# Initial conv with its short convolution in pieces, C copies ahead of tanh, an early C pair in later passes, last stores in two queues

### What is the reference?

```python
D_MODEL, SEQ, DEPTH = 1024, 2048, 2      # D_A = D_C = 384, D_B = 256, D_FF = 4096

def trunk_layer(h, p_i, st_a, st_p, st_c, pos0, ...):
    n = rms_norm(h, g_mix)
    a_v, a_g, u_b, c_b, c_c, c_x = split(n @ w_in)
    glu = a_v * sigmoid(a_g)                                   # A: long convolution, 31 taps
    ya = causal_depthwise_conv(concat([st_a, glu]), conv_a_w) + conv_a_b
    out_a = silu(layer_norm(ya, ln_a_g, ln_a_b))
    pooled = multiscale_pool(concat([st_p, u_b]), pos0)        # B: window means 2/4/8/16
    out_b = einsum(pooled, pool_w) * pool_scale
    out_c = c_b * causal_depthwise_conv(concat([st_c, c_c * c_x]), conv_c_w)   # C: 3 taps
    h = h + concat([out_a, out_b, out_c]) @ w_out
    h = h + square(relu(rms_norm(h, g_mlp) @ w_up)) @ w_down
    h = h + sigmoid(rms_norm(h, g_ple) @ w_ple_gate) * (p_i @ w_ple_proj)
    return h, new states
...
y = rms_norm(h, final_norm_g)
```

### Which lines change?

- Pass 0, VectorE: `conv_c_rows` of chunk 0 is cut in three parts, put behind the take-outs of groups 1, 2 and 3; the window means of B's chunk 1 move behind group 4. After the LayerNorm the order of the gated products, the window means, and the convolutions of chunks 1 and 2 against `gated_a` changes, `gated_a(2)` stands between the rows and the products of chunk 2.
- Pass 0, ScalarE: the copies `c` of chunks 1 and 2 come before the `silu` work (scale, tanh) of the following chunk.
- Passes 1 to 3: the `cc`, `cx` pair of chunk 0 and the first tile stands before group 4 of the long convolution on TensorE, with its copy and its gated product placed to match; the LayerNorm's last sums now stand beside the second tile's pair.
- Chunk 0 of C uses the buffer V0 in all passes.
- The last tile's eight result chunks: the odd ones are stored from ScalarE's queue.

```diff
@@ -400,9 +400,11 @@
         out = [("square", g, None) for g in range(6)]
         if n == 0:
             out[0:0] = [("c", 0, t) for t in tiles]
-            out += [("ln", 0, None), ("silu", 0, None)]
+            out += [("ln", 0, None), ("c", 1, tiles[0]), ("silu", 0, None), ("c", 1, tiles[1]), ("silu", 1, None)]
+            return out + [("c", 2, t) for t in tiles] + [("silu", 2, None), ("pool", 0, None)]
         else:
-            out += [("c", 0, tiles[0]), ("ln", 0, None)] + [("c", 0, t) for t in tiles[1:]]
+            out[4:4] = [("c", 0, tiles[0])]
+            out += [("ln", 0, None)] + [("c", 0, t) for t in tiles[1:]]
             out += ([("ln_s", 0, None)] if seg else []) + [("silu", 0, None)] + gates(2, 3)
         out += [("c", 1, tiles[0]), ("silu", 1, None)] + [("c", 1, t) for t in tiles[1:]] + [("silu", 2, None)]
         out += [("silu_s", 0, None)] if seg else []
@@ -417,7 +419,7 @@
 
     def v_rows(self, n, j):
 
-        return self.V0 if n == 0 and j == 0 else self.V
+        return self.V0 if j == 0 else self.V
 
     def window_rows(self, n):
         return self.UTW[n == 0][2:4]
@@ -596,6 +598,12 @@
             if g == 5:
                 ins.then_inc(*M.inc("mm", "ln_q", n))
 
+        def ln_end(n, seg):
+            ln_sums(n, 5)
+            rest.append(self.bank_of[("ln_q", n)])
+            if seg == 1:
+                ln_sums_samples(n)
+
         def ln_sums_samples(n):
             pb = bank(("ln_ss", n), ("xm_s", n))
             pe.wait_ge("ya_s", n, 2)
@@ -636,22 +644,24 @@
                 cc(0, t)
                 cx(0, t)
             for g in range(6):
+                if n > 0 and g == 4:
+                    cc(0, tiles[0])
+                    cx(0, tiles[0])
                 conv(n, g)
                 if g >= 2:
                     ln_sums(n, g - 2)
             for j in range(3):
+                if n == 0 and j == 0:
+                    ln_sums(n, 4)
+                    ln_end(n, seg)
                 for t in tiles:
-                    if n > 0 or j > 0:
+                    if j > 0 or n > 0 and t.li:
                         cc(j, t)
-                    if j == 0 and t is tiles[0]:
-                        ln_sums(n, 4)
-                    if n > 0 or j > 0:
+                        if (j, t.li) == (0, 1):
+                            ln_sums(n, 4)
                         cx(j, t)
-                    if j == 0 and t is tiles[0]:
-                        ln_sums(n, 5)
-                        rest.append(self.bank_of[("ln_q", n)])
-                        if seg == 1:
-                            ln_sums_samples(n)
+                        if (j, t.li) == (0, 1):
+                            ln_end(n, seg)
                 if j == 2:
                     pool_map(n, tiles)
                 if j == 0:
@@ -916,6 +926,12 @@
                 ple_tanh(n if what == "ple" else n - 1, m, t)
                 if what == "ple" and m == 7 and t is SEG_TILES[1][-1]:
                     warm(AF.Ln)
+            elif what == "fo" and kind == "fin" and t is SEG_TILES[1][-1] and m % 2:
+                last_out(m, t)
+
+        def last_out(m, t):
+            act.wait_ge("fo", "fin", LAST, m, t.idx)
+            nc.scalar.dma_start(out=self.yt[:, m:m + 1, t.h0:t.h0 + t.w], in_=self.H[:, m:m + 1, t.h0:t.h0 + t.w]).then_inc(*M.dma("y_out"))
 
         t = SEG_TILES[0][0]
         nc.scalar.dma_start(out=self.PRM[:], in_=self.prm).then_inc(*M.dma("prm_in"))
@@ -1120,28 +1136,31 @@
             conv_c_rows(n, l, seg, j)
             conv_c_products(n, seg, j)
 
-        def conv_c_rows(n, l, seg, j):
+        def conv_c_rows(n, l, seg, j, parts=(0, 1, 2)):
 
             w0, w1, w2 = (self.col(P_CCW + l * 9 + k * 3 + j) for k in range(3))
...
             acc = self.RS[:, 0:1024].rearrange("p (s m) -> p s m", s=8)
-            chained(nc.vector.tensor_scalar(acc, self.v_rows(n, j)[:, 2:10, :], w2, None, op0=ALU.mult))
-            chained(nc.vector.scalar_tensor_tensor(acc, self.v_rows(n, j)[:, 1:9, :], w1, acc, op0=ALU.mult, op1=ALU.add))
-            ins = nc.vector.scalar_tensor_tensor(acc, self.v_rows(n, j)[:, 0:8, :], w0, acc, op0=ALU.mult, op1=ALU.add)
-            if seg == 1:
-                v0, v1, v2 = self.SCC[:, j, :, 0], self.SCC[:, j, :, 1], self.STV[:, j, 2:18]
-                a = self.RS[:, 1024:1040]
-                chained(nc.vector.tensor_scalar(a, v2, w2, None, op0=ALU.mult))
-                chained(nc.vector.scalar_tensor_tensor(a, v1, w1, a, op0=ALU.mult, op1=ALU.add))
-                ins = nc.vector.scalar_tensor_tensor(a, v0, w0, a, op0=ALU.mult, op1=ALU.add)
-            chained(ins)
+            if 0 in parts:
+                dve.wait_ge("v", n, j, SEG_TILES[seg][-1].idx)
+                if seg == 0:
+                    nc.vector.memset(self.v_rows(n, j)[:, 0:2, 0:1], 0.0)
+                    nc.vector.tensor_copy(self.VC[:, j, :], self.v_rows(n, j)[:, 8:10, 127])
+                else:
+                    nc.vector.tensor_copy(self.v_rows(n, j)[:, 0:2, 0:1], self.VC[:, j, :].unsqueeze(2))
+                    nc.vector.tensor_copy(self.STV[:, j, 0:2], self.v_rows(n, j)[:, 8:10, 127]).then_inc(*M.inc("stv", n, j))
+                chained(nc.vector.tensor_copy(self.v_rows(n, j)[:, 0:2, 1:128], self.v_rows(n, j)[:, 8:10, 0:127]))
+                chained(nc.vector.tensor_scalar(acc, self.v_rows(n, j)[:, 2:10, :], w2, None, op0=ALU.mult))
+            if 1 in parts:
+                chained(nc.vector.scalar_tensor_tensor(acc, self.v_rows(n, j)[:, 1:9, :], w1, acc, op0=ALU.mult, op1=ALU.add))
+            if 2 in parts:
+                ins = nc.vector.scalar_tensor_tensor(acc, self.v_rows(n, j)[:, 0:8, :], w0, acc, op0=ALU.mult, op1=ALU.add)
+                if seg == 1:
+                    v0, v1, v2 = self.SCC[:, j, :, 0], self.SCC[:, j, :, 1], self.STV[:, j, 2:18]
+                    a = self.RS[:, 1024:1040]
+                    chained(nc.vector.tensor_scalar(a, v2, w2, None, op0=ALU.mult))
+                    chained(nc.vector.scalar_tensor_tensor(a, v1, w1, a, op0=ALU.mult, op1=ALU.add))
+                    ins = nc.vector.scalar_tensor_tensor(a, v0, w0, a, op0=ALU.mult, op1=ALU.add)
+                chained(ins)
 
         def conv_c_products(n, seg, j):
             for t in SEG_TILES[seg]:
@@ -1166,10 +1185,8 @@
 
         def mixing(n, l, seg):
             tiles = SEG_TILES[seg]
-            if n == 0:
-                for t in tiles:
-                    gated_x(n, 0, t)
-                conv_c_rows(n, l, seg, 0)
+            for t in tiles if n == 0 else []:
+                gated_x(n, 0, t)
             for g in range(6):
                 if g == 4 and seg == 0:
                     for j in range(3):
@@ -1177,17 +1194,19 @@
                     nc.vector.tensor_copy(self.GC[:], self.GQ[:, :, 128:132]).then_inc(*M.inc("gc", n))
                 if g == 0 and n > 0:
                     dve.wait_ge("pld", n, 0)
+                if g == 4 and n > 0:
+                    gated_x(n, 0, tiles[0])
                 conv_out(n, l, g)
                 if n > 0 and g < len(SEG_TILES[1 - seg]):
                     gated_ple(n - 1, 1, SEG_TILES[1 - seg][g])
                 if seg == 1 and g == 4:
                     states(n, l, 2)
-                if n == 0 and g == 3:
+                if n == 0 and 1 <= g <= 3:
+                    conv_c_rows(n, l, seg, 0, (g - 1,))
+                if n == 0 and g == 4:
                     window_means(n, seg, 1)
             if seg == 0:
                 dve.wait_ge("gc", n)
-            if n > 0:
-                gated_x(n, 0, tiles[0])
             variance(n)
             for j in range(3):
                 centred(n, j)
@@ -1204,14 +1223,24 @@
                 samples_norm(n)
             if seg == 1:
                 pool_samples(n)
-            if n > 0:
-                conv_c(n, l, seg, 0)
-                gates(n - 1, 2, 3)
+            if n == 0:
+                window_means(n, seg, 0)
+                gated_x(n, 1, tiles[0])
+                gated_a(n, 0)
+                gated_x(n, 1, tiles[1])
+                conv_c(n, l, seg, 1)
+                gated_a(n, 1)
+                for t in tiles:
+                    gated_x(n, 2, t)
+                conv_c_rows(n, l, seg, 2)
+                gated_a(n, 2)
+                conv_c_products(n, seg, 2)
+                return
+            conv_c(n, l, seg, 0)
+            gates(n - 1, 2, 3)
             gated_a(n, 0)
             gated_x(n, 1, tiles[0])
             gated_a(n, 1)
-            if n == 0:
-                window_means(n, seg, 0)
             for t in tiles[1:]:
                 gated_x(n, 1, t)
             conv_c(n, l, seg, 1)
@@ -1525,7 +1554,7 @@
                 if what == "fo" and kind == "nx" and m == 7:
                     sp.wait_ge("fo", kind, n, m, t.idx)
                     nc.sync.dma_start(out=self.yt[:, :, t.h0:t.h0 + t.w], in_=self.H[:, :, t.h0:t.h0 + t.w]).then_inc(*M.dma("y_out"))
```

(15 more changed lines are left out.)

### What does the profiler show before the change?

How to read it: one execution, slowest core, us unless ns; L and a number is a source line. 1 busy time by engine, 2 the same in 40 slices (tenths; PEclk the granted TensorE clock), 3 DMA queues, 4 the chain that set the end, 5 groups by cost and what they waited for, 6 DMA issues and landing times.

```text
span 1541.4 us, 25644 instructions; the slowest of 8 cores (1532.6 to 1541.4 us)
## 1 busy us (share of the span) xinstructions
PE 1477.1 (96%) x8770; PEld 840.9 (55%) x8770; DVE 761.8 (49%) x1311; ACT 572.0 (37%) x1139; POOL 463.3 (30%) x677
## 2 busy tenths in 40 slices
PE   5789999999999999999999999999999999999996
PEld 2454444445666666666565544444466666666654
DVE  5664443432875444462467443343177644433267
ACT  4254543002265553211244554300225465321045
POOL 2315341112514451111431625111161255111114
PEclk9899999999999999999999999999999999999998
DMA  9728654655646648455556555555553654654743
GB/s 197 124 57 173 83 90 62 96 84 79 102 82 86 90 69 142 60 81 72 86 98 109 77 83 89 71 83 82 89 103 61 101 83 63 89 83 78 128 110 112
DMA packets 116638, 142.77 MB, mean 93 GB/s; under 512 B 50496, under 2 KB 59616, under 8 KB 116448
## 3 DMA queue, kind: packets, MB, share of 16 engines
q0 software_dynamic: 59408, 106.08, 47.3%
q1 hardware_dynamic: 56384, 33.87, 8.5%
q10 hardware_dynamic: 720, 1.17, 0.3%
HBM read 232.13 MB, written 16.95 MB: 162 GB/s over the span
## 4 chain that ended last, share of the span: by engine, by line
PE 84%; DVE 5%; DMA 5%; issue 2%; ACT 2%; POOL 1%; DVEq 0%; SPq 0%; ACTq 0%; POOLq 0%
PE pb L481 47%; PE pb L716 29%; PE pb L494 5%; DMA gd<-R 2%; DMA WS<-w_in 2%; DMA R<-gd 1%; PE pb L522 1%; PE pb L573 1%; PE pb L588 1%; DVE RS L1136 1%; DVE RS L1137 1%; ACT R L853 1%; DVE R L1061 1%; DVE H L970 0%; DVE RS L1135 0%
## 5 line engine op out<-in xcount | busy, mean ns | idle before, releaser
L481 PE MATMUL pb<-N,WS 128*128 128x384 bf16 (+2 forms) x3600 | 625.6, 335 | 1.4 <-DMA WS<-w_in 1.0
L481 PEld LDWEIGHTS pb<-N,WS 128*128 128x128 bf16 x3600 | 351.4, 98 | 267.4 <-issue 2.4
L716 PE MATMUL pb<-R,WS 128*128 128x512 bf16 (+2 forms) x2560 | 458.8, 338 | 0.0
L716 PEld LDWEIGHTS pb<-R,WS 128*128 128x128 bf16 x2560 | 250.1, 98 | 197.0 <-issue 1.0
L1242 DVE TENSOR_SCALAR pb<-pb 128x512 f32<-128x512 f32 (+2 forms) x320 | 189.4, 596 | 258.6 <-PE pb L481 242.2
L804 ACT ACTIVATE SQ<-H 128x512 bf16<-128x512 f32 (+2 forms) x240 | 130.1, 542 | 430.0 <-DVE H L1249 390.2
L914 ACT ACTIVATE R<-pb 128x512 bf16<-128x512 f32 (+2 forms) x320 | 162.0, 514 | 211.6 <-DVE pb L1242 211.3
L481 PE MATMUL pb<-R,WS 128*128 128x512 bf16 (+2 forms) x1016 | 191.9, 340 | 5.1 <-ACT R L872 3.1
L1248 DVE TENSOR_TENSOR pb<-pb,RS 128x512 f32<-128x512 f32 (+2 forms) x80 | 47.7, 596 | 287.9 <-PE pb L716 287.6
L1321 POOL DMA_DIRECT2D WS<-w_down x128 | 67.7, 532 | 383.8 <-PE pb L716 285.8
L481 PEld LDWEIGHTS pb<-R,WS 128*128 128x128 bf16 x1016 | 99.3, 98 | 85.1 <-issue 9.3
(11 more groups left out here) (147 smaller groups left out, 1133.9 us busy)
## 6 DMA issues: line engine op xcount, KB each, us to landing
WS<-w_up POOLq DMA_DIRECT2D x128, 256.0 KB, 4.0
WS<-w_down POOLq DMA_DIRECT2D x128, 256.0 KB, 4.6
WS<-w_in POOLq DMA_DIRECT2D x59, 256.0 KB, 5.6
WS<-w_out POOLq DMA_DIRECT2D x32, 256.0 KB, 5.6
WS<-w_pg POOLq DMA_DIRECT2D x32, 256.0 KB, 5.1
yt<-H SPq DMA_DIRECT2D x2, 2048.0 KB, 12.5
H<-xt SPq DMA_DIRECT2D x12, 256.0 KB, 21.4
gd<-R SPq DMA_DIRECT2D x12, 256.0 KB, 4.6
```

What stands on the lines that cost most here:

```text
L481: ins = nc.tensor.matmul(pb[:, 0:cols], self.slot(i)[:, k0 + k, :], rhs(k), start=(at == 0), stop=(at == len(order) - 1))
L716: ins = nc.tensor.matmul(pb[:, 0:t.w], self.slot(i)[:, k, :], self.HID[:, kq * 8 + k, t.lo:t.lo + t.w], start=(kq == 0 and k == 0), stop=( ...
```

### What were the times without the change?

| | before |
|---|---|
| time, median of 3 runs | 1541.59 us (1540.7 to 1541.68) |
| profiled execution: its time | 1542.41 us |
| its span on the slowest core | 1541.4 us |
| TensorE matmuls busy | 1477.1 us (96%) |
| VectorE, ScalarE, GpSimd busy | 761.8, 572.0, 463.3 us |
| granted clock of TensorE, slowest core, mean | 0.989 |
| TensorE idle in pass 0's mixing, 60 to 121 us, by wait | 6.3 + 3.9 + 0.8 us |
| TensorE idle for `gd` (L573), passes 1 to 3 | 8.2 us in 3 waits |
| granted clock, 70 to 80 us and 110 to 121 us | 0.66, 0.84 |
| DMA share 121 to 130 us and 130 to 150 us | 0.93, 0.99 |
| end: last VectorE result, end of the last issue on SyncE's queue, end of span | 1537.6, 1539.3, 1541.4 us |
| stores of `yt` on SyncE's queue after 1518.57 us | 22 in 20.72 us |

### What did the forecast say?

TensorE, busy 96% of the span, was taken as the bound, so only its idle and slow-clock stretches could give time: 1541.6 - 10 (pass 0) - 3 (passes 1 to 3) - 0.7 (last stores) = 1527.9 us; predicted 1528, range 1523 to 1534.

### Faster or slower?

Run time went down by 0.5%.

The changed kernel takes 1533.9 us in the median of all its five executions, and the kernel before on the same chip 1540.7 us. In one of the five, and in some of those of the experiments, the cores of one die ran at a lower clock, and all medians from here on are of the other executions, for the changed kernel 1533.2 us (1532.23 to 1534.67), and in two of the experiments of two executions only. The ratio is 0.995, with a 95% interval of 0.9935 to 0.9964. So the change saves 7.5 us (6.8 by the median of all five), where 13.6 us had been forecast (1528 us). The 1533.9 us lies inside the range of 1523 to 1534 only by its edge.

A forecast was written before the change was run, and what follows sets the result against it.

The forecast's parts named there:

- Pass 0, forecast 10 us: Pass 0: shorter TensorE waits and fewer matmuls at a lower clock were to save 10 us.
- the short convolution in pieces: Pass 0, VectorE: take-outs keep pace, removing TensorE's 6.27 us wait; last LayerNorm sums end about 6 us before 87.17.
- the new order and the early copies: Pass 0 after the LayerNorm: VectorE's waits for ScalarE disappear, worth 4 to 5 us more.
- The forecast wait of about 1 us ahead of w_out: Pass 0: TensorE's own work after the LayerNorm sums would leave it waiting about 1 us.
- The danger that the earlier w_out would only wait for weights: Pass 0's end: DMA share 0.93 to 0.99 from 121 to 150 us could give the 10 us back; slower, chance 0.03.
- The pair in passes 1 to 3: Passes 1 to 3: C projections fill TensorE's transfer wait and the clock no longer falls; 1 us per pass, 3 in all.
- VectorE's chain: Passes 1 to 3: VectorE's work was to start 1 to 1.5 us earlier, counted as 1 us per pass.
- The 8.2 us of waiting for the transfer: Passes 1 to 3: TensorE's transfer waits, 8.2 us in all, which the early C projections were to fill.
- the slow case: Earlier w_out waits for weights; longer waits in passes 1 to 3 drop the clock, 1 us or more each: about 1545 us.
- The last stores: Kernel end: SyncE's last issue ended 1.7 us after VectorE's last result; two queues give about 0.7 us.

### Why was the prediction right in its direction and wrong by half in its size?

**The main cause.** The kernel became faster, 1540.7 to 1533.2 us, because in pass 0 TensorE no longer waits so long for VectorE's work and no longer runs slowly behind these waits. From the first matmul of pass 0's long convolution to that of pass 1 it takes 333.2 instead of 345.2 us (median of the cores): 12.0 us less. The waits up to w_out fell from 10.9 to 3.4 us, and the rest is matmuls at full clock. The kernel became only about half as much faster as forecast (7.5 us, not 13.6) because the pair of C projections put ahead of the long convolution's group 4 in the later passes costs about 4 us instead of gaining 3. With the pair taken back alone the changed kernel took 1528.16 to 1530.42 us, with it 1532.23 to 1534.67 us, 4.0 us between the medians. The pair put alone into the kernel before made it 6.4 us slower (1540.4 to 1546.8 us).

That the time still fell inside the stated range, at its edge, owes something to luck: pass 0 gave 2 us more than was counted, and covered part of what the pair took.

**Pass 0, forecast 10 us, measured 12.0 us: the mechanism right, the size somewhat low.** It was said that the short convolution in pieces would bring the last LayerNorm sums about 6 us forward. Counted from the first convolution matmul they come 7.0 us earlier (15.7 instead of 22.7 us, median), and with the pieces alone the way from pass 0's first convolution matmul to pass 1's is 7.0 us shorter. It was said that the new order and the early copies add 4 to 5 us; the rest is 5.0 us. The forecast wait of about 1 us ahead of w_out measured 1.69 us. The danger that the earlier w_out would only wait for weights did not come: behind that wait no core's TensorE waits for a transfer before pass 1.

**The pair in passes 1 to 3, forecast a gain of 3 us: the wrong step, wrong in sign.** It was said that the pair would fill TensorE's wait for the transfer of the long convolution's input, and that VectorE's chain behind it would start earlier. Two readings failed.

- The 8.2 us of waiting for the transfer came from the page of the slowest core, and that core was the slowest in part because of these waits. In pass 1 the eight cores waited 2.9, 0, 1.3, 0, 1.3, 2.3, 3.9 and 2.6 us, in pass 2 0.9, 0, 2.0, 0, 0, 2.5, 3.1 and 0 us, and in pass 3 only two of them, 0.6 and 3.5 us. The core of the page adds up to 8.2 us, the median core to about 3 us. The wait of core 0 and then the lack of one on core 1, lines of the view of the waits in pass 1 of the kernel before:

```profile
PE pb L573 <- DMA R<-gd: 2.9, 1, 2.9
PE pb L481 <- DVE R L1149: 1.6, 1, 1.6
```

```profile
PE pb L481 <- DVE R L1149: 1.6, 1, 1.6
PE pb L618 <- DVE R L1117: 0.3, 1, 0.3
```

- Where the transfer is hardly waited for, most of the pair does not fill a wait; it is work in front of the LayerNorm's last sums. In pass 2 it takes 3.4 us where core 0 waited 0.91 us, and the sums come 2.4 us later in the pass (17.6 instead of 15.2 us behind its first convolution matmul, median). From them VectorE needs 13.4 us until it releases the PSUM bank that TensorE wants; that number is 13.3 or 13.4 us on every core in the kernel before, in the changed one, with the pair alone and without it. So everything behind moves 2.4 us, TensorE waits 5.14 instead of 1.65 us, and the matmuls behind that wait run at a lower clock (granted 0.63 from 800 to 807 us), another 2.4 us: 2.72 instead of 1.46, 0.85 instead of 0.49, 2.19 instead of 1.46 us. Together that is 4.8 us of the 4.9 that pass 2 lost (362.5 to 367.4 us, from its first convolution matmul to that of pass 3).

The forecast had seen that the work is taken from behind the sums and that the wait there grows. It set VectorE's chain 1 to 1.5 us earlier in each pass; in pass 2 it starts 2.4 us later, and in passes 1 and 3 it starts 0.9 us later on the cores that had not waited for the transfer. And it kept the clock's cost for the slow case only. Behind the 5.14 us wait of pass 2 the matmuls ran slow on all eight cores of every profiled kernel with the pair early there. In passes 1 and 3, where the last wait for VectorE grew from 1.64 to 2.44 us, they ran slow in 19 of 64 cases, each about 1 us; without the pair they did in none. So passes 1 and 3 gave nothing: 371.5 to 371.2 us and 53.3 to 53.5 us in the whole change.

The Trainium skill, "TensorE: Matmul & The Clock Gate", section "What's actually happening", says that the clock has two levels, 1.2 and 2.4 GHz, set by how busy the engine has been recently. This trace agrees: from 800 to 807 us, behind the wait of 5.14 us, the granted clock is 0.63 of full on average, part of that stretch at 1.2 GHz and the rest at 2.4 GHz, and it is 1.00 from 807 us on.

**The last stores, forecast a gain of 0.7 us: not seen.** It was said that two queues for the last stores would end the kernel earlier. With all stores back in one queue the kernel took 1532.56 and 1533.86 us, the changed one 1532.23 to 1534.67 us. The term was read from one core, where SyncE's last issue ended 1.7 us after VectorE's last result; over all cores the end comes 2.3 to 5.3 us after that result in every kernel measured, however many queues there are.

**The end of the last pass, not in the forecast: 1.7 us lost on most cores.** From the last pool map to the last matmul a core takes either 327.8 to 327.9 or 329.3 to 329.6 us. The difference is whether the clock drops behind the same wait of 2.65 us. On core 0 of the kernel before the granted clock of the 5.8 us behind it is 1.00, on core 0 of the changed kernel 0.71. Both cores, timeline of TensorE:

```profile
1488.41 1.46 PE L481 MATMUL pb<-R,WS 128*128 128x384 bf16 x8 [2.65 <-ACT R L872]
```

```profile
1480.24 2.01 PE L483 MATMUL pb<-R,WS 128*128 128x384 bf16 x8 [2.65 <-ACT R L882]
...
1483.01 2.16 PE L483 MATMUL pb<-R,WS 128*128 128x384 bf16 x8
```

In one profiled execution of each kernel, two of eight cores had the drop in the kernel before, seven in the changed one, eight with the pair alone put into the kernel before, five in the changed kernel without the pair, and seven in the kernel before with the pieces alone. It comes with the pieces and without them, with the pair and without it, so no single part of the change explains it; what decides it stays open.

### What carries over to other kernels?

The wait of the slowest core is not the wait of the kernel on eight cores: here the wait for one transfer through DRAM differed from core to core (0 to 3.9 us), and the page shows the core that was hit, so such a wait is read on all cores before work is moved into it. Work moved ahead of a chain of fixed length gains only as much as the wait it fills and delays the chain by the rest (in pass 2 a pair of 3.4 us delayed it by 2.4 us), and what it leaves empty behind is a longer wait that can also cost the clock (another 2.4 us). Where one engine's long instructions stand ahead of short ones that another engine waits for, cutting them in pieces can pay in full: here it took away a wait of 6.27 us and gave 7.0 us.

### What had not been expected

- VectorE's stretch from the last LayerNorm sum to the release of the bank in pass 2 was 13.3 to 13.4 us on every core of all seven kernels, while on core 0 its start moved by up to 14 us.
- The same wait of 2.65 us in the last pass was followed by full clock on some cores and by a lower one on others (granted 1.00 and 0.71 over 5.8 us), 1.7 us apart.
- One VectorE instruction with two inputs in SBUF took 2.72 us beside GpSimd's work and 1.28 us after it; moving it behind the take-outs of the long convolution's first groups also took it out of GpSimd's way.
- Transfers of the same size through DRAM made cores wait between 0 and 3.9 us at the same point of the program.
